# Four attention scores as one batch in a shared ring of four PSUM banks

**Profile.** How to read it: one execution, slowest core, us unless ns; L and a number is a source line. 1 busy time by engine, 2 the same in 40 slices (tenths; PEclk the granted TensorE clock), 3 DMA queues, 4 the chain that set the end, 5 groups by cost and what they waited for, 6 DMA issues and landing times.

```text
span 3013.9 us, 56159 instructions; the slowest of 8 cores (2999.3 to 3013.9 us)
## 1 busy us (share of the span) xinstructions
PE 2884.4 (96%) x18308; PEld 1573.5 (52%) x18308; DVE 1299.4 (43%) x2691; ACT 1154.0 (38%) x2198; POOL 1227.7 (41%) x1298
## 2 busy tenths in 40 slices
PE   5999999998699999999999999999999999999999
PEld 2556676655355555555555555455545555554554
DVE  2534535434353255235424533452364246425633
ACT  4434435342352254236325423532362244225321
POOL 1642643425164326425431732343253317333542
PEclk8999999999899999999999999999999999999999
DMA  9555556879946444634644454844354453535442
GB/s 176 98 100 91 112 108 113 146 149 166 189 79 121 81 83 77 125 66 84 117 78 85 95 95 95 175 98 85 69 97 96 82 101 62 110 65 102 81 88 69
DMA packets 72568, 309.54 MB, mean 103 GB/s; under 512 B 17120, under 2 KB 31456, under 8 KB 42976
## 3 DMA queue, kind: packets, MB, share of 16 engines
q0 software_dynamic: 45024, 263.34, 49.4%
q1 hardware_dynamic: 27264, 42.61, 4.5%
HBM read 557.96 MB, written 19.15 MB: 191 GB/s over the span
## 4 chain that ended last, share of the span: by engine, by line
PE 88%; DVE 3%; DMA 3%; issue 3%; ACT 2%; POOL 1%; SPq 0%; DVEq 0%; ACTq 0%; POOLq 0%
PE ps L846 52%; PE ps L1016 13%; PE ps L1029 8%; PE ps L984 4%; PE ps L947 4%; PE ps L906 1%; PE ps L937 1%; PE ps L882 1%; PE ps L857 1%; DMA WMT<-wspt 1%; DMA WMTS<-wsps 1%; DVE xnT L1190 1%; POOL bt L1425 1%; DVE tmp L1176 1%; DMA home<-xp 1%
## 5 line engine op out<-in xcount | busy, mean ns | idle before, releaser
L846 PE MATMUL ps<-xnT,ring 128*128 128x384 bf16 (+5 forms) x9888 | 1888.5, 338 | 71.9 <-DVE KTe L1199 22.2
L846 PEld LDWEIGHTS ps<-xnT,ring 128*128 128x128 bf16 x9888 | 926.2, 98 | 850.0 <-issue 146.2
L1349 DVE SCALAR_TENSOR_TENSOR tmp<-tmp,ps 128x384 f32<-128x384 f32 (+3 forms) x552 | 321.2, 583 | 839.8 <-ACT tmp L1158 574.5
L1158 ACT ACTIVATE tmp<-ps,BGH 128x384 f32<-128x384 f32 (+3 forms) x552 | 333.1, 604 | 827.9 <-PE ps L846 816.5
L1483 POOL TENSOR_TENSOR tmp<-tmp 128x384 f32<-128x384 f32 (+3 forms) x184 | 192.9, 1049 | 523.8 <-DVE tmp L1349 523.7
L1425 POOL TENSOR_TENSOR bt<-PA,home 128x512 bf16<-128x512 f32 x296 | 368.6, 1270 | 91.8 <-ACT PA L1101 91.0
L1376 POOL DMA_DIRECT2D ring<-wp x240 | 135.7, 566 | 624.1 <-PE ps L871 245.0
L1029 PE MATMUL ps<-MBR,ring 128*128 128x384 bf16 (+3 forms) x1472 | 277.9, 339 | 2.7 <-POOL MBR L1483 2.7
L1483 POOL TENSOR_TENSOR MBR<-tmp 128x384 bf16<-128x384 f32 (+3 forms) x184 | 194.0, 1055 | 200.3 <-DVE tmp L1349 198.3
L1043 ACT ACTIVATE tmp<-ps 128x384 f32<-128x384 f32 (+3 forms) x200 | 99.2, 496 | 341.9 <-PE ps L846 339.4
L1029 PEld LDWEIGHTS ps<-MBR,ring 128*128 128x128 bf16 x1472 | 141.3, 98 | 117.8 <-issue 4.1
(11 more groups left out here) (108 smaller groups left out, 2353.0 us busy)
## 6 DMA issues: line engine op xcount, KB each, us to landing
ring<-wp POOLq DMA_DIRECT2D x132, 1024.0 KB, 7.8
ring<-wp POOLq DMA_DIRECT2D x96, 1152.0 KB, 9.4
ring<-wp POOLq DMA_DIRECT2D x12, 512.0 KB, 5.1
home<-xp SPq DMA_DIRECT2D x32, 192.0 KB, 7.7
yp<-tmp SPq DMA_DIRECT2D x32, 192.0 KB, 3.6
home<-xp SPq DMA_DIRECT2D x16, 256.0 KB, 7.8
home<-biasall SPq DMA_DIRECT2D x4, 1024.0 KB, 27.2
sko<-ck SPq DMA_DIRECT2D x4, 960.0 KB, 11.5
```

The lines of the kernel that those rows point to most:

```text
L846: mm = pe.matmul(out, w[:, k, c0:c0 + nc_], xnT[:, k, cols], start=(k == 0), stop=(k == NCH - 1))
L1158: act.activation(TMPS[tg.index][:, 0:tl.n], PSB[psg.index][:, 0:tl.n], AF.Tanh, bias=BGH[:, bcol:bcol + 1], scale=0.5).then_inc(up("tgh", ...
L1349: dve.scalar_tensor_tensor(tg[:, 0:n], tg[:, 0:n], 1.0, PSB[it["psa"].index][:, 0:n], op0=ALU.add, op1=ALU.mult).then_inc(up("tg", key), 1)
```

**Timings so far.**

| what | value |
|---|---|
| time, median of 3 runs (range) | 3014.86 us (3012.23 to 3017.51) |
| the profiled execution's own time | 3015.47 us |
| its span on the slowest core (all cores) | 3013.9 us (2999.3 to 3013.9) |
| granted TensorE clock, mean of each core | 0.988 to 0.991 |
| TensorE matmul busy | 2884.4 us (96%) |
| VectorE busy | 1299.4 us (43%) |
| ScalarE busy | 1154.0 us (38%) |
| GpSimd busy | 1227.7 us (41%) |

**Task.**

```python
def _sink_attend(q, k, v, dist, valid, sinks):
    s = jnp.einsum("...qkgd,...skd->...kgqs", q, k).astype(jnp.float32) * (HEAD_DIM ** -0.5)
    s = s - _alibi_slopes()[:, :, None, None] * dist.astype(jnp.float32)
    s = jnp.where(valid, s, NEG_INF)
    ...
    e = jnp.exp(s - mx)
    prob = e / (e.sum(axis=-1, keepdims=True) + jnp.exp(sink - mx))
    return jnp.einsum("...kgqs,...skd->...qkgd", prob.astype(v.dtype), v)
```

**Change tried.** All four scores of a block (two kv heads, two halves) become one step that takes four banks from one ring of banks 4 to 7; the two outputs take theirs from the same ring. A block's scores begin where those of h = 0 began before when blocks are four dense steps apart; the outputs come 5 and 6 dense steps after them, where before they came 3 and 4 after the scores of h = 1. The product of kv head 0 with the own keys' bias moves from GpSimd to VectorE (signal `ptv`), one dense step behind the scores. ScalarE's exponentials keep their three buffers and are done kv by kv.

```diff
+    psum_block = Ring(range(4, 8), banks)
...
-                scored = [Item(h=h, **about) for h in range(2)]
+                scored = Item(**about)
...
+                def scores():
+                    it = scored
+                    for kv in range(2):
+                        for h in range(2):
+                            x = "%d%d" % (kv, h)
+                            it["sc" + x] = psum_block.take()
+                            it["sc" + x].until = ("ex", (si, l, gb, kv, h))
+                            it["ex" + x] = exs.take()
+                            it["ex" + x].until = ("ptv" if (kv, h) == (0, 1) else "pt", (si, l, gb, kv, h))
+                            it["pt" + x] = bts.take()
+                            outs[kv]["pt%d" % h] = it["pt" + x]
+                    do("att_scores", it)
+                    weave.after(1, lambda: do("att_bias", it))
...
-                        it["pso"] = now["att"] = psum_att.take()
+                        it["pso"] = now["att"] = psum_block.take()
...
-                return [(scores(0), []), (scores(1), [out(0), out(1)])]
+                return scores, [out(0), out(1)]
...
-                        weave.after(3 + k, out)
+                        weave.after(5 + k, out)
...
-                        last = ("pt", (si, l, tiles[-1].blocks[-1], 1, 1)) if home(si + 1, tn.t) == HOME[si][2] else ("xn", (si, l, 0, NCH - 1))
+                        last = ("ya", (si, l, tiles[-1].blocks[-1], 1)) if home(si + 1, tn.t) == HOME[si][2] else ("xn", (si, l, 0, NCH - 1))
...
+                    for h in range(2):
+                        scs = [it["sc%d%d" % (kv, h)] for kv in range(2)]
+                        for sc in scs:
+                            q.wait_ge(*free(sc))
...
                             for kv in range(2):
                                 pr = slice(64 * kv, 64 * kv + 64)
+                                pe.matmul(PSB[scs[kv].index][:].rearrange("p (g t) -> p g t", g=4),
+                                          KTe[pr, bc + 128 * h:bc + 128 * h + 128], QT[pr, :, bc:bc + 128],
+                                          start=True, stop=True).then_inc(up("ps", scs[kv]), 1)
...
-                    q.wait_ge(*at("pt", (si, l, gb, kv, 1)))
+                    q.wait_ge(*at("pt" if kv else "ptv", (si, l, gb, kv, 1)))
...
                     for kv in range(2):
+                        for h in range(2):
+                            ps, ex = it["sc%d%d" % (kv, h)], it["ex%d%d" % (kv, h)]
+                            q.wait_ge(*free(ex))
+                            q.wait_ge(*at("ps", ps))
+                            act.activation(EXS[ex.index], PSB[ps.index][:], AF.Exp, scale=0.125).then_inc(
+                                up("ex", (it["si"], it["l"], it["gb"], kv, h)), 1)
...
+                elif what == "att_bias":
...
+                    q.wait_ge(*free(pt))
+                    q.wait_ge(*at("ex", (si, l, gb, 0, 1)))
+                    dve.tensor_tensor(BTS[pt.index][:], EXS[ex.index], bias_of(si, bias, bias + 1)[:, 0, :], op=ALU.mult).then_inc(
+                        up("ptv", (si, l, gb, 0, 1)), 1)
...
-                    for kv in range(2):
+                    for kv, h in ((0, 0), (1, 0), (1, 1)):
```

More of the change, by code:

```diff
@@ L360, in att_steps @@
                 about = dict(si=si, l=l, tl=tl, bi=bi, gb=gb, bc=bc, slot=bc // 128, first=si == 0 and gb == first_out)
-                scored = [Item(h=h, **about) for h in range(2)]
+                scored = Item(**about)
                 outs = [Item(kv=kv, **about) for kv in range(2)]
-                def scores(h):
-                    def step():
-                        it = scored[h]
-                        for kv in range(2):
[L368 to L375, removed]
+                def scores():
[11 more added lines that the diff above has]
+                    weave.after(1, lambda: do("att_bias", it))
                 def out(kv):
@@ L432, in order_of_work @@
             dense = [fn for c in range(4) for tl in tiles for fn in b_steps(tl, c)]
-            atts = [x for tl in tiles for bi, gb in enumerate(tl.blocks) for x in att_steps(tl, bi, gb)]
+            atts = [att_steps(tl, bi, gb) for tl in tiles for bi, gb in enumerate(tl.blocks)]
             begun = 0
@@ L886, in _ @@
                 elif what == "att_scores":
-                    si, l, tl, h, bc, gb = it["si"], it["l"], it["tl"], it["h"], it["bc"], it["gb"]
+                    si, l, tl, bc, gb = it["si"], it["l"], it["tl"], it["bc"], it["gb"]
                     q.wait_ge(*at("qk", (si, l, tl.t, 3)))
                     q.wait_ge(*at("qk", (si, l, tl.t, "k")))
[L890 to L894, removed]
+                    for h in range(2):
+                        scs = [it["sc%d%d" % (kv, h)] for kv in range(2)]
+                        for sc in scs:
+                            q.wait_ge(*free(sc))
+                        if gb == "S" and h == 0:
+                            q.wait_ge(*at("ck", l))
+                            for nn in range(NSEQ):
+                                for kv in range(2):
+                                    pr = slice(64 * kv, 64 * kv + 64)
+                                    mm = pe.matmul(PSB[scs[kv].index][:, nn * 32:(nn + 1) * 32].rearrange("p (g t) -> p g t", g=4),
+                                                   CKT[pr, nn, :], QT[pr, :, bc + nn * TS:bc + (nn + 1) * TS], start=True, stop=True)
+                                    if nn == NSEQ - 1:
+                                        mm.then_inc(up("ps", scs[kv]), 1)
+                        else:
+                            if it["slot"] == 0 and h == 0:
+                                q.wait_ge(*at("prev_k", (si, l)))
@@ L1219, in _ @@
                             up("d_wms" if it["small"] else "d_wmt", l), 1)
+                elif what == "att_bias":
+                    si, l, gb, ex, pt = it["si"], it["l"], it["gb"], it["ex01"], it["pt01"]
+                    bias = 6 if gb == "S" else 2
+                    q.wait_ge(*at("bias0", si))
+                    if gb == "S" or it["first"]:
+                        q.wait_ge(*at("bias1", si))
+                    q.wait_ge(*free(pt))
+                    q.wait_ge(*at("ex", (si, l, gb, 0, 1)))
+                    dve.tensor_tensor(BTS[pt.index][:], EXS[ex.index], bias_of(si, bias, bias + 1)[:, 0, :], op=ALU.mult).then_inc(
+                        up("ptv", (si, l, gb, 0, 1)), 1)
                 elif what == "att_out":
@@ L1415, in _ @@
                 elif what == "att_scores":
-                    si, l, gb, h = it["si"], it["l"], it["gb"], it["h"]
+                    si, l, gb = it["si"], it["l"], it["gb"]
                     q.wait_ge(*at("bias0", si))
@@ L1419, in _ @@
                         q.wait_ge(*at("bias1", si))
-                    for kv in range(2):
+                    for kv, h in ((0, 0), (1, 0), (1, 1)):
                         bias = kv + (4 + 2 * h if gb == "S" else 2 if h else 4 if it["first"] else 0)
-                        ex, pt = it["ex%d" % kv], it["pt%d" % kv]
+                        ex, pt = it["ex%d%d" % (kv, h)], it["pt%d%d" % (kv, h)]
                         q.wait_ge(*free(pt))
```

**After the run.** Run time went up by 1.2%.

| | before | after |
|---|---|---|
| time, median (range) | 3013.94 us (3012.23 to 3017.51) | 3051.94 us (3048.93 to 3053.39) |
| ratio to before, 95% interval | 1 | 1.0123 (1.0106 to 1.0141) |
| span of the profiled execution, slowest core | 3013.9 us | 3047.3 us |

The change makes the kernel 1.2% slower.

A forecast was written before the change was run, and what follows sets the result against it. The prediction took TensorE, busy 96% of the span, to bound the kernel. Its terms, -8 - 8 + 5 + 12 us, came to about zero; leaning slightly to a gain, it forecast 3012 us, range 2994 to 3032 us.

The forecast's parts named there:

- What bounds the kernel: TensorE, busy 96% of the span and hardly waiting in attention; only its losses around the attention matmuls can be won.
- The gain by later outputs: Outputs' waits for bias products on GpSimd, 10.8 us in 16 waits: 8 us of them were to go.
- The gain by fewer entries into the scores: Scores interrupting the dense stream: half the entries, 0.1 to 0.15 us each for some 70 blocks, saves 7 to 10 us.
- the two bank waits: Waits from putting score and output banks in one ring: 5 us for outputs, about 12 us for scores.
- outputs that wait for the next block's first exponential: Blocks four dense steps apart: no wait with 512 columns, perhaps 0.2 us with 384, 5 us in all.
- The sum: All gains and costs around attention together: -8 - 8 + 5 + 12 us, about zero.
- The other bank wait: First group's first two layers: scores take a preceding output's bank; nine stalls of 0.5 to 2.4 us, about 12 us.
- The product on VectorE: VectorE takes 74 bias products, mostly within its idle time; no cost was added to the forecast for them.
- the prediction's bound of 94: VectorE's 74 bias products take at most 94 us by GpSimd's price.
- The prediction's way to the slower side: VectorE's extra product delays convolution chain and exponentials; TensorE waits 0.4 us per block, 3032 us; chance of slower 0.31.
- The range: Time of the whole kernel: 3012 us expected, between 2994 and 3032 us.
- the lean to a gain: Whole kernel slightly faster, 3012 us; chances faster 0.36, same 0.33, slower 0.31.

**Why the prediction was wrong.**

The main cause of the loss is the batch: a block's four scores take four of the eight banks until their exponentials are done, so the outputs lost the two banks that were theirs and fall into a ring that the next block's scores have just filled. TensorE waited 27.8 us for outputs to be normalised before it could write scores, and 17.8 us for exponentials before it could write outputs, 45.6 us in all, neither for data. The kernel went from 3013.94 to 3051.94 us. The moved product alone gave a ratio of 0.9992 (0.9981 to 1.0004), and the common ring alone, with scores in pairs, 3018.73 and 3022.86 us against 3017.42 to 3019.10: neither costs this by itself. Each kernel with the batch lost: with all products back on GpSimd the ratio was 1.0101, with blocks begun every four dense steps 1.0057, and with the outputs in the dense steps' banks about 1.009.

- **What bounds the kernel.** The prediction said that TensorE, busy 96%, bounds it, and that only its idle time could change. That held: busy time 2884.4 before, 2881.0 us after, and the span grew by idle time alone.
- **The gain by later outputs, put at 8 us.** Right in kind, and more: the outputs' 10.8 us of waits for GpSimd products are gone, also with all products back on GpSimd.
- **The gain by fewer entries into the scores, put at 7 to 10 us,** because one batch interrupts the dense stream once and two pairs twice. It was not measured as a whole. Where the four scores ran through, they held TensorE 0.54 us (from 2534.90 to the next dense step at 2535.44), where two pairs took 0.33 each before. Where the second pair waited for a bank, as at 2527.16 us, the batch was split in two again.
- **The step that failed: the two bank waits, put at 5 and 12 us.** The mechanism was named in the prediction, and both places too; the sizes were wrong, 45.6 us in place of 17.
- **The first of them, outputs that wait for the next block's first exponential,** was put at 5 us, and 17.8 came (32 waits). The sum set the end of that exponential (2.2 us after the scores begin) against TensorE's arrival (2.4 us) and called that no wait. With a dense step of 512 columns both came so: at 1145.77 us four scores begin, the exponential ends 2.25 us later, and TensorE is free after 2.44. But its weight load begins only about 0.3 us after the exponential's end, so 0.16 us were waited even there; the sum had left this out. It also took one sequence for all. In the last four layers the exponential ended mostly 2.5 to 2.9 us after the scores began, behind the convolution's first tap on ScalarE, and TensorE waited 0.4 to 0.7 us there, 24 times, 13.2 us in all: as much as the attention stretches of these layers grew.
- **The other bank wait,** scores right behind an output, was put at nine stalls in two layers, 12 us. Those two layers held 11 waits of 15.8 us. The third, with four blocks seven steps apart, was not in the sum: it held 3 more of 4.0 us and grew by 8.8 us. Another 20 waits, 8.0 us, came in the later layers, for which none was forecast. In the first three layers dense steps waited too, and their attention stretches grew by 27.1 us. With blocks begun every four dense steps in all layers, those stretches fell from 166.5 to 144.7 us (139.4 before) and the ratio from 1.0123 to 1.0057 (1.0037 to 1.0076): about 20 us of the loss stood in the uneven spacing of these three layers.
- **The product on VectorE, called mostly hidden, and not in the sum.** Right when it is moved alone. Its 74 products took 95 us, as the prediction's bound of 94 said. Inside the change it is not free: put back on GpSimd, the attention stretches were 10 us shorter in all, and the ratio 1.0101 (1.0077 to 1.0125) against 1.0123 (1.0106 to 1.0141), some 7 us within overlapping intervals. The prediction's way to the slower side, VectorE's chain delaying banks by 0.4 us per block, is thus a smaller part of the loss. With the scores begun one dense step earlier it grew: scores waited 75.0 us for normalisations, and the kernel took 3107.57 us.
- **The range.** It ended at 3032 us, since the bank waits were put at 17 us. Of the trace, 45.6 us of new waits, less 10.8 us of old ones, make 34.8 us; the span less TensorE's busy time grew by 36.8. The sum itself came to a loss of 1 us; no row stood behind the lean to a gain.

What stays open: how much of the remaining 17 us, with even spacing, is the batch's four banks, how much ScalarE's order, and how much the product on VectorE. Moving the scores ahead removed the outputs' waits for exponentials (1.6 us left) but brought larger ones. Giving the outputs banks of the dense ring instead removed both waits by name, and 22.4 us of waits for the convolution's last tap stood there instead; the kernel took 3042.93 to 3049.88 us, with 3016.52 to 3022.09 before on that chip. That a shortage of banks, and not the later work of ScalarE and VectorE behind the batch, would remain wherever the outputs are put, is argued and not shown.

**What to carry to other kernels.**

Count the banks that are live at once, with the time from a matmul's end to the release, before a batch is made larger: a buffer that loses its own slots turns the latency of its consumers into waits of the engine that bounds the kernel. When a ring is shared by steps that are interleaved at several spacings, check the order of takes at each spacing, since a pattern that costs little at four steps apart may, at five or six, put a producer right behind the step whose release it needs. A wait that just closes on paper is not closed: add the hand-over between the engines, about 0.3 us here from the end of an exponential to the weight load that waits for it.

**What the runs showed of the hardware.**

A VectorE product whose two inputs both lie in SBUF stood still while GpSimd's products ran back to back. In the change's timeline, on VectorE and then on GpSimd:

```profile
320.03 3.76 DVE L1234 TENSOR_TENSOR bt<-PA,home 128x512 bf16<-128x512 f32 x1 [1.32 <-ACT PA L1106]
```

```profile
319.52 3.72 POOL L1441 TENSOR_TENSOR bt<-PA,home 128x512 bf16<-128x512 f32 x3
```

GpSimd's three products end at 323.24 us, VectorE's one at 323.79; at its shortest it takes 679 ns, in the median 1296. The Trainium skill, in "SBUF — State Buffer", section "Who interferes with whom", says that a VectorE instruction with two SBUF inputs contends with a GpSimd instruction that reads SBUF, and that the pair of ports they share is an exclusive lock. The trace agrees, and shows the block to last over three instructions of the other engine. It goes the other way too:

```profile
1142.33 0.81 DVE L1234 TENSOR_TENSOR bt<-PA,home 128x512 bf16<-128x512 f32 x1
...
1142.55 1.72 POOL L1441 TENSOR_TENSOR bt<-PA,home 128x512 bf16<-128x512 f32 x1
```

This GpSimd product began while VectorE's was running and took 1.72 us. All 37 of GpSimd's products that took over 1.4 us in the change began while a VectorE product of this kind was running; the other 185 took 1.27 us on average.

After one wait of 3.05 us TensorE came back at half its clock: in the kernel whose scores begin one dense step earlier, the eight dense matmuls after it took 3.54 us, where eight of 512 columns took 1.90 us in the kernel before. Busy times and granted clock of that kernel during the wait, after it, and later, and at the end after another wait (us:us, us, busy time of PE, PEld, DVE, ACT and POOL, PEclk, DMA share, GB/s):

```profile
2609.60:2612.60 3.00, 0.01 (x2) 0.00 (x0) 2.58 (x8) 0.98 (x3) 0.00 (x0) 1.00 0.65 134
2613.00:2616.30 3.30, 3.30 (x10) 1.15 (x9) 0.00 (x0) 1.69 (x3) 3.12 (x3) 0.51 0.00 0
2616.65:2618.20 1.55, 1.55 (x14) 0.72 (x11) 1.29 (x5) 0.65 (x2) 1.20 (x1) 1.00 0.00 0
...
2345.10:2348.40 3.30, 3.30 (x25) 1.65 (x24) 1.12 (x3) 1.83 (x4) 3.11 (x3) 1.00 0.00 0
```

The granted clock is 1.00 in the wait, 0.51 (the lower of its levels, 1.2 GHz) in the stretch after it, and 1.00 (2.4 GHz) again behind that, so this wait cost 3.05 us and then about 1.6 more. Not every such wait did: after one of 2.78 us, which ended at 2344.77 us, the clock stayed at 1.00 (last row), and the next eight matmuls took 1.90 us.
